# First loads of an eight-core decoder trunk: constants in one transfer, X and the first weights in another order

## The diff under test

Five tables of constants become three things: gains, taps, mask and the bias table are one array of 128 x 81 (one transfer, first on SyncE), and the sinks go behind all of X. The state table is stored so that a partition's row is one piece of 1 KB instead of 8 pieces of 128 bytes, and is issued ahead of weight 4; the one-hot rows are issued ahead of weight 6. Weights 1, 2 and 3 are issued when planes 3, 5 and 7 of tile 0 have landed. Tile 1 of X is issued when plane 7 has landed; tiles 1 and 2 come in four parts of two planes, tiles 3 and 4 in two halves as before. The waits on the tables follow. The amount of arithmetic is the same.

```diff
+X_PARTS = [8, 4, 4, 2, 2]
...
-    GA = cmk("GA", [40], F32)
-    CW = cmk("CW", [24], F32)
+    CST = cmk("CST", [81], F32)
+    GA, CW, CM, RELT = CST[:, 0:40], CST[:, 40:64], CST[:, 64:65], CST[:, 65:81]
...
     def x_ready(ni, m, ti):
-        return {0: ("x%d_%d" % (ti, m // 4 if ti else m),), 1: ("cout_add", m, ti), 2: ("down_add", 0, 2, m, ti),
+        if ni == 0:
+            return ("x%d_%d" % (ti, m * X_PARTS[ti] // NCH),)
+        return {1: ("cout_add", m, ti), 2: ("down_add", 0, 2, m, ti),
                 3: ("o_add", m, ti), 4: ("down_add", 1, 2, m, ti)}[ni]
...
     def gpsimd_program(e):
         pool = Queue(e)
-        e.dma_start(out=OHB[:, :], in_=onehot[:, :]).then_inc(*landed("constp", 0))
-        e.dma_start(out=SCB[:, :, :, :], in_=scT.rearrange("(k p) b t -> p k b t", p=128)).then_inc(*landed("constp", 1))
         for n, piece in enumerate(PIECES):
...
-            if n == 3:
-                pool.wait_ge(*at("x0_7"))
+            if 1 <= n <= 3:
+                pool.wait_ge(*at("x0_%d" % (2 * n + 1)))
+            if n == 4:
+                e.dma_start(out=SCB[:, :, :, :], in_=scT.rearrange("p (k b t) -> p k b t", k=8, b=16)).then_inc(*landed("state_in"))
             if n == 6:
-                pool.wait_ge(*at("x1_1"))
+                pool.wait_ge(*at("x1_3"))
+                e.dma_start(out=OHB[:, :], in_=onehot[:, :]).then_inc(*landed("onehot_in"))
...
     def sync_program(e):
         sp = Queue(e)
-        for i, (dst, src) in enumerate(((GA[:, :], gall[:, :]), (CW[:, :], cwd[:, :]), (CM[:, :], cmask_d[:, :]),
-                                        (RELT[:, :], rel[:, :]), (SNK[0:16, :], sinks[:, :]))):
-            e.dma_start(out=dst, in_=src).then_inc(*landed("const", i))
+        e.dma_start(out=CST[:, :], in_=consts[:, :]).then_inc(*landed("const"))
         xv = xT.rearrange("(k p) c -> p k c", p=128)
         for ti, (c0, c1) in enumerate(T_in):
-            for k in range(NCH if ti == 0 else 0):
-                e.dma_start(out=X[:, k, c0:c1], in_=xv[:, k, c0:c1]).then_inc(*landed("x0_%d" % k))
-            for h in range(2 if ti else 0):
-                e.dma_start(out=X[:, 4 * h:4 * h + 4, c0:c1], in_=xv[:, 4 * h:4 * h + 4, c0:c1]).then_inc(*landed("x%d_%d" % (ti, h)))
+            per = NCH // X_PARTS[ti]
+            if ti == 1:
+                sp.wait_ge(*at("x0_7"))
+            for h in range(X_PARTS[ti]):
+                e.dma_start(out=X[:, per * h:per * (h + 1), c0:c1], in_=xv[:, per * h:per * (h + 1), c0:c1]
+                            ).then_inc(*landed("x%d_%d" % (ti, h)))
+        e.dma_start(out=SNK[0:16, :], in_=sinks[:, :]).then_inc(*landed("sink_in"))
```

More of the change, by code:

```diff
@@ L253, in build_once @@
     xT = dram_in("xT", [D, NT])
-    scT = dram_in("scT", [D, 16, 2])
+    scT = dram_in("scT", [128, 256])
     ck = dram_in("ck", [16, 128, 128])
@@ L257, in build_once @@
     cv = dram_in("cv", [16, 128, 128])
-    gall = dram_in("gall", [128, 40])
-    cwd = dram_in("cwd", [128, 24])
+    consts = dram_in("consts", [128, 81])
     sinks = dram_in("sinks", [16, 1])
-    rel = dram_in("rel", [128, 16])
     onehot = dram_in("onehot", [128, 384])
-    cmask_d = dram_in("cmask", [128, 1])
     wp = dram_in("wp", [len(STORED), 128, 1024])
@@ L314, in cmk @@
         return t
-    GA = cmk("GA", [40], F32)
-    CW = cmk("CW", [24], F32)
+    CST = cmk("CST", [81], F32)
+    GA, CW, CM, RELT = CST[:, 0:40], CST[:, 40:64], CST[:, 64:65], CST[:, 65:81]
     ONES = cmk("ONES", [128], BF16)
     ONESM = cmk("ONESM", [64], BF16)
-    CM = cmk("CM", [1], F32)
     U32 = cmk("U32", [NCH, 66], F32)
     SCB = cmk("SCB", [NCH, 16, 2], BF16)
-    RELT = cmk("RELT", [16], F32)
     EF = cmk("EF", [16], F32)
@@ L411, in bias_rows @@
             bank["bias"] = b
-            pe.wait_ge(*at("constp", 0))
+            pe.wait_ge(*at("onehot_in"))
             pe.wait_ge(*at("rel_hi"))
@@ L747, in scalar_program @@
             elif what == "consts":
-                act.wait_ge(*at("const", 4))
+                act.wait_ge(*at("sink_in"))
                 e.activation(out=NSK[0:16, :], in_=SNK[0:16, :], func=AF.Copy, scale=-1.0).then_inc(*done("minus_sink"))
@@ L764, in scalar_program @@
                     act.wait_ge(*at("gated", *CONV_UNITS[no - 2]))
+                act.wait_ge(*at("const"))
                 act.wait_ge(*at("u", m, ti))
@@ L849, in norm_scale @@
             b = bank["norm", ni, ti]
-            dve.wait_ge(*at("const", 4))
+            dve.wait_ge(*at("const"))
             dve.wait_ge(*at("root", ni, ti))
@@ L972, in vector_program @@
                 if ti == 0:
-                    dve.wait_ge(*at("constp", 1))
+                    dve.wait_ge(*at("state_in"))
                     if m >= 2:
@@ L1197, in make_in_maps @@
     gs = np.stack([g_mix[0], g_ffn[0], g_mix[1], g_ffn[1], g_final], 0)
-    gall = np.ascontiguousarray(gs.reshape(5, 8, 128).transpose(2, 0, 1).reshape(128, 40))
+    gall = gs.reshape(5, 8, 128).transpose(2, 0, 1).reshape(128, 40)
     cw = f(inputs['conv_w'])[0]
-    cwd = np.ascontiguousarray(cw.reshape(3, 8, 128).transpose(2, 0, 1).reshape(128, 24))
+    cwd = cw.reshape(3, 8, 128).transpose(2, 0, 1).reshape(128, 24)
     rel = np.zeros((128, 16), np.float32)
@@ L1230, in make_in_maps @@
     shared = dict(
-        gall=gall, cwd=cwd, sinks=sinks, rel=rel, onehot=onehot, wp=wp,
+        sinks=sinks, onehot=onehot, wp=wp,
     )
@@ L1243, in make_in_maps @@
         m['xT'] = np.ascontiguousarray(rows.T)
-        m['scT'] = np.ascontiguousarray(state_conv[16 * c:16 * (c + 1)].transpose(2, 0, 1))
+        m['scT'] = np.ascontiguousarray(
+            state_conv[16 * c:16 * (c + 1)].transpose(2, 0, 1).reshape(8, 128, 32).transpose(1, 0, 2).reshape(128, 256))
         m['ck'] = np.ascontiguousarray(cache_k[16 * c:16 * (c + 1)])
@@ L1247, in make_in_maps @@
         m['cv'] = np.ascontiguousarray(cache_v[16 * c:16 * (c + 1)])
-        m['cmask'] = np.full((128, 1), 0.0 if c == 0 else 1.0, np.float32)
+        cmask = np.full((128, 1), 0.0 if c == 0 else 1.0, np.float32)
+        m['consts'] = np.ascontiguousarray(np.concatenate([gall, cwd, cmask, rel], 1))
         in_maps.append(m)
```

## The program it belongs to

```python
def rms_norm(x, g):
    xf = x.astype(jnp.float32)
    y = xf * lax.rsqrt(jnp.mean(xf * xf, axis=-1, keepdims=True) + EPS)
    return (y * g.astype(jnp.float32)).astype(x.dtype)

def conv_mixer(h, prev, w_conv_in, conv_w, w_conv_out):
    T = h.shape[1]
    b, c, xi = jnp.split(h @ w_conv_in, 3, axis=-1)
    u = c * xi
    up = jnp.concatenate([prev.astype(u.dtype), u], axis=1)
    v = conv_w[0] * up[:, 0:T] + conv_w[1] * up[:, 1:T + 1] + conv_w[2] * up[:, 2:T + 2]
    y = (b * v) @ w_conv_out
    return y, up[:, -CONV_STATE:]

def trunk(x, ...):
    for i in range(DEPTH):
        h = rms_norm(x, g_mix[i])
        y, st = conv_mixer(h, conv_prev[j], ...)   # layer 0; layer 1: attention
        x = x + y
        x = x + swiglu(rms_norm(x, g_ffn[i]), w_gate[i], w_up[i], w_down[i])
    return rms_norm(x, g_final), ...
```

## The kernel as it stood

| what | us |
|---|---|
| time, median of 3 runs | 1513.54 (1513.01 to 1515.11) |
| the profiled execution's own time | 1511.11 |
| its span on the slowest core (all cores: 1505.6 to 1509.6) | 1509.6 |
| TensorE matmuls busy | 1446.1 (96%) |
| VectorE, ScalarE, GpSimd busy | 650.9, 430.9, 147.9 |
| share of TensorE in the chain that ended last | 91% |
| first plane of X issued | 3.40 |
| first matmul of the convolution | 26.56 |

### Profiler output for the unedited kernel

The page is one execution under the profiler, slowest core; times in us unless marked ns, Lnnn a source line. Parts: engine busy times, 40 slices in busy tenths (PEclk is TensorE's granted clock), DMA queues, the critical chain, the costliest instruction groups (busy, mean ns, idle before and its releaser), DMA issues.

```text
span 1509.6 us, 22882 instructions; the slowest of 8 cores (1505.6 to 1509.6 us)
## 1 busy us (share of the span) xinstructions
PE 1446.1 (96%) x8114; PEld 749.5 (50%) x8114; DVE 650.9 (43%) x1126; ACT 430.9 (29%) x776; POOL 147.9 (10%) x277
## 2 busy tenths in 40 slices
PE   3899999989999999999999999988999999999996
PEld 1345555545555555555556444454555555555553
DVE  1766556722242124322277477762224222422257
ACT  3522223421101110011245678852110111011143
POOL 1000000110000000000001222220000000000000
PEclk9999999999999999999999999999999999999998
DMA  9349322561221212212104988873122222222124
GB/s 202 103 60 146 49 32 29 49 92 27 37 40 31 41 25 41 42 29 42 29 1 72 143 134 134 131 117 48 29 42 43 36 33 38 43 36 40 31 64 181
DMA packets 64076, 95.95 MB, mean 64 GB/s; under 512 B 17088, under 2 KB 33984, under 8 KB 63936
## 3 DMA queue, kind: packets, MB, share of 16 engines
q0 software_dynamic: 47744, 70.96, 31.9%
q1 hardware_dynamic: 16224, 23.54, 6.5%
HBM read 153.16 MB, written 14.30 MB: 111 GB/s over the span
## 4 chain that ended last, share of the span: by engine, by line
PE 91%; DVE 3%; issue 2%; ACT 2%; DMA 1%; SPq 1%; DVEq 0%; ACTq 0%
PE ps L465 43%; PE ps L445 25%; PE ps L428 11%; PE ps L553 7%; DVE H L857 2%; PE ps L615 1%; PE ps L406 1%; PE ps L620 1%; PE ps L580 1%; DMA X<-xT 1%; PE ps L402 1%; PE ps L521 0%; SPq L1114 0%; ACT REC L822 0%; DVE YST L857 0%
## 5 line engine op out<-in xcount | busy, mean ns | idle before, releaser
L465 PE MATMUL ps<-H,WR 128*128 128x448 bf16 (+1 forms) x3520 | 654.4, 347 | 8.0 <-DVE H L857 7.4
L465 PEld LDWEIGHTS ps<-H,WR 128*128 128x128 bf16 x3520 | 340.6, 97 | 320.6 <-issue 14.8
L445 PE MATMUL ps<-SB,WR 128*128 128x448 bf16 (+1 forms) x2080 | 387.2, 347 | 0.0
L902 DVE TENSOR_TENSOR SB<-SG,ps 128x448 bf16<-128x448 f32 (+1 forms) x220 | 133.7, 608 | 510.1 <-PE ps L465 508.5
L715 ACT ACTIVATE SG<-ps 128x448 f32<-128x448 f32 (+1 forms) x220 | 117.3, 533 | 722.0 <-PE ps L465 722.0
L445 PEld LDWEIGHTS ps<-SB,WR 128*128 128x128 bf16 x2080 | 200.8, 97 | 183.5
L1103 POOL DMA_DIRECT2D WR<-wp x266 | 140.7, 530 | 1273.9 <-PE ps L465 602.1
L888 DVE TENSOR_TENSOR X<-X,ps 128x448 f32<-128x448 f32 (+1 forms) x280 | 169.7, 608 | 161.3 <-PE ps L445 160.8
L428 PE MATMUL ps<-H,WR 128*128 128x448 bf16 (+1 forms) x960 | 192.6, 358 | 8.2 <-DVE H L857 7.6
L428 PEld LDWEIGHTS ps<-H,WR 128*128 128x128 bf16 x960 | 93.5, 98 | 106.2 <-issue 22.1
L685 ACT ACTIVATE SQ<-X 128x448 bf16<-128x448 f32 (+2 forms) x160 | 85.5, 566 | 118.4 <-DVE X L888 79.2
(11 more groups left out here) (84 smaller groups left out, 469.0 us busy)
## 6 DMA issues: line engine op xcount, KB each, us to landing
WR<-wp POOLq DMA_DIRECT2D x234, 256.0 KB, 5.3
X<-xT SPq DMA_DIRECT2D x8, 896.0 KB, 19.9
WR<-wp POOLq DMA_DIRECT2D x32, 224.0 KB, 4.1
yT<-YST SPq DMA_DIRECT2D x4, 1792.0 KB, 6.4
Bscr<-REP SPq DMA_DIRECT2D x1, 3072.0 KB, 35.8
X<-xT SPq DMA_DIRECT2D x8, 225.0 KB, 11.0
yT<-YST SPq DMA_DIRECT2D x4, 320.0 KB, 5.3
TB<-Bscr POOLq DMA_DIRECT2D x2, 512.0 KB, 12.6
```

The lines of the kernel that those rows point to most:

```text
L445: mm = e.matmul(ps[:, b, 0:n], lhsT=w[:, k, :], rhs=src[:, k, c0:c1], start=k == 0, stop=k == npl - 1)
L465: mm = e.matmul(ps[:, b, 0:n], lhsT=w[:, k, :], rhs=H[:, k, c0:c1], start=k == 0, stop=k == NCH - 1)
L902: e.tensor_tensor(out=SB[:, jj, c0:c1], in0=SG[:, SG_NO[l, j, ti] % 3, 0:n], in1=ps[:, bank["up", l, j, ti], 0:n], op=ALU.mult).then_inc(* ...
```

## Forecast, written ahead of the run

Only the loads were taken to bound the kernel where the change acts: 8.2 us saved by plane 7 landing earlier, less 0.7 us at tile 1, sum -7.5 us, giving 1506 us, range 1502.5 to 1510.5.

## On the chip

The edit hardly moved the run time (-0.35%).

The changed kernel takes 1508.22 us against 1513.31 us in the same measurement; the ratio of the two is 0.9965, 95% interval 0.9953 to 0.9977. It is faster, by 5.1 us where 7.5 us were forecast. The profiled execution has a span of 1505.1 us on its slowest core.

What follows compares the result with a forecast made beforehand.

Steps and rivals of the forecast that it cites:

- Plane 7, the last of tile 0, at 14.8 us, 8.2 us saved: Start of kernel: 2.45 MB ahead of plane 7 at 250 GB/s land it at 14.8 us instead of 23.0, removing 8.2 us.
- the slow transfers of the first 12 us: Start of transfers: 104 and 142 GB/s while state table and three weights shared the engines, then 250 to 308.
- 0.7 us given back at tile 1: Squares of tile 1: tile 1 and three weights, 2.6 MB, land near 26 us, just in time; 0.7 us taken off.
- the held-back weights: Weights issued later, at the convolution's start: claimed to have 5 us or more to spare.
- The strongest way to the other side: First 12 us slow from the transfers' start itself: 2.45 MB near 18 us, tile 1 near 31, 1512 us; no separate chance.
- Tile 1 held until plane 7 has landed: Issue of tile 1 only at plane 7: named as what could give time back, 0.7 us taken off.
- What is saved ahead of the first products reaches the end: From the convolution's first matmul on, TensorE holds the chain, so time saved ahead of it should reach the end.

## Review

### Why the direction was right and the size too large

**The main cause.** The kernel is 5.1 us faster (1513.31 to 1508.22 us; 7.5 us were forecast) because the first product, the first matmul of the convolution, starts 7.4 us earlier (25.0 to 17.6 us, mean of the cores): the transfer engines no longer move most of the small tables and two more weights ahead of tile 0 of X. With the tables alone changed the first product came 3.4 us earlier and the kernel took 1509.78 us; with the second to fourth weight alone issued later it came 3.4 us earlier as well, and the kernel took 1509.55 us. The 3.4 us of the tables hold an issue of X that is 1.9 us earlier; no run separates the two. It is not 7.4 us in the end because the next stage then waits for the same engines: 2.5 us are given back before TensorE has summed the squares of tile 1 (the sum of tile 1).

**Plane 7, the last of tile 0, at 14.8 us, 8.2 us saved: held, in part by luck.** The last wait of tile 0 ended at 14.0 us on the slowest core, and the first product came 7.4 us earlier in the mean, 9.0 us from slowest core to slowest core; the forecast had read its start from the slowest core. Its terms missed and cancelled: it let 2.45 MB flow from 3.5 us on at 250 GB/s and added 1.5 us until the last signal, for which it had no row. By 14 us 2.2 MB had moved; the first packet started at 2.1 us, the first three slices of 4 us show 78, 176 and 234 GB/s, and the last packet of tile 0 ended at 13.7 us, 0.4 us ahead of the signal. The forecast put the slow transfers of the first 12 us down to small rows and weights. That holds, for they were not slow through the start of the transfers alone: with the tables changed alone, plane 0 landed at 6.1 us beside three weights; with the tables kept and one weight, at 12.9 us, though it was also issued 1.9 us later. The Trainium skill, "DMA: Bandwidth & Descriptors", section Specifications, asks for at least 512 B in a transfer to reach line rate. The trace agrees in direction: packets under 512 B fall from 2288 to 928 in the first 160 us, and with the tables alone changed the slice of 4 to 8 us moved 138 GB/s where the kernel before moved 104, with three weights beside X in both; part of that can be the earlier issue.

**0.7 us given back at tile 1: this is the step that failed; it measured 2.5 us.** The forecast let tile 1 and three weights land together, 2.6 MB at 250 GB/s or 10.4 us after plane 7, just in time for the squares, and gave the held-back weights 5 us or more to spare. TensorE did wait for weight 4 on six of the eight cores (0.7 us in the mean of all) and for the squares of tile 1 on all of them (1.2 us). Three things were wrong in the sum.

- A weight was counted as 256 KB. That is what lands in bf16, and what the trace counts. A piece of the stored weights is 128 x 1024 values in f32, so 512 KB are read (the description ahead of the prediction, 256 KB in f32, has the same mistake). The page of the changed kernel shows it (queue: packets, MB, share of the time of the 16 engines):

```profile
q0 software_dynamic: 46848, 70.96, 32.4%
q1 hardware_dynamic: 15856, 23.54, 6.5%
...
HBM read 153.16 MB, written 14.30 MB: 111 GB/s over the span
```

  The queue of the weights (q0) lands 70.96 MB. From memory 153.16 MB are read, while all queues together move 95.95 MB, of which 14.30 MB are written back: 71.5 MB more are read than land on the core, about the 70.96 MB of the weights once more. What it costs shows in the two queues between 14 and 34 us (X is on q1):

```profile
q1 hardware_dynamic: 1722, 2.92, 51.7%
q0 software_dynamic: 844, 1.34, 45.9%
```

  In its share of the time X went at 282 GB/s (2.92 MB in 51.7% of 20 us), the weights at 146 GB/s by landed bytes.

- About 0.35 of the 0.52 MB of weights 1 and 2 were taken as moved ahead of plane 7. They are issued only at 12.20 and 13.41 us, because planes 3, 5 and 7 land within little more than 2 us of each other, so five weights and not three run beside tile 1.

- The tiles behind tile 1 were taken at nothing. Of the 2.92 MB that the queue of X moved between 14 and 34 us, tile 1 is 1.84 MB; about 1.1 MB belong to later tiles, whose issue starts at 16.9 us.

Put right, an estimate from these rates: tile 1 takes 1.84 MB / 282 GB/s = 6.5 us, five weights 1.31 MB / 146 GB/s = 9.0 us, from 14.0 us on: 29.5 us. The 1.1 MB of later tiles would be 3.9 us more, 33.4 us. Tile 1 was complete at 33.7 us. That the weights cost most of it is shown: without three of them tile 1 was complete at 30.0 us, the sum of tile 1 ended 14.0 us after the first product instead of 16.3, and the kernel took 1505.59 us, near the 1506 us that were forecast. That the later tiles cost something is argued only, as no run held them back.

**The strongest way to the other side came true in one half.** The forecast had named it: a slow start of the transfers that stays, with plane 7 near 18 us, tile 1 landing near 31 us as before, its squares waiting, and 1512 us. Tile 1 landed even later, at 33.7 us, and its squares did wait, though for another reason; but the first part did not come, plane 7 landed at 14.0 us, and only 2.5 us were lost.

**Tile 1 held until plane 7 has landed.** The forecast saw what could be given back in this wait. With the wait alone taken out the kernel took 1510.60 us: tile 1 came 6 us earlier on the slowest core, weights 1, 3 and 4 came late instead, and the sum of tile 1 ended 3.1 us later. So the wait gains. The Trainium skill, "DMA: Bandwidth & Descriptors", section Queues, rings and completion order, says that each engine takes turns between its queues packet by packet. The trace agrees in so far as the weights come later when the queue of X has no gap: without the wait weight 4, issued 0.7 us later, let TensorE go on at 32.87 us instead of 29.87.

**What is saved ahead of the first products reaches the end: held.** The 4.9 us at the sum of tile 1 stand unchanged at the first matmul of the output projection, 190 us later. In the spans of the two profiled executions 4.0 us are left, but that is one execution of each kernel. Over all the executions on record that the ratios use, 21 of the kernel before and 5 of the changed one, the mean span of a core falls from 1509.5 to 1504.2 us, by 5.3 us, and the mean granted clock is 0.9897 and 0.9895. So no loss behind the sum of tile 1 is shown.

### What to carry to other kernels

At the start of a kernel count the transfers by need and by what they cost the engines: small rows and weights that are needed late go behind the first tile, and both were worth the same here, 3.4 us each, the tables together with an earlier issue of X. Then make the same count for the next stage, with the loads that were moved there and those queued behind it; the saving shrinks to what that stage leaves (7.4 to 4.9 us here). A load that casts is counted by the bytes it reads, not by those that land: by bytes read the weights here moved 292 GB/s, an estimate at twice the landed 146, beside the 282 of X.

### What the runs showed of the hardware that was not expected

- A casting load of weights moved 146 GB/s by landed bytes where X, which is not cast, moved 282 GB/s in the same 20 us; a casting load reads twice the bytes that land. The two also differ in the queue that issues them, and no run separates cast and queue.
- A few small tables delay a large transfer more than their size tells: with 200 KB of tables ahead of it or beside it, plane 0 of X landed 9.5 us after its issue (3.41 to 12.93 us) with one weight beside it; with 40 KB ahead of it, 4.6 us after its issue (1.51 to 6.10 us) with three weights beside it.
- Without the wait of tile 1 the granted clock between 34 and 50 us was 0.79 to 0.89 on the eight cores, 0.85 in the mean: a part of these 16 us at 1.2 instead of 2.4 GHz, after TensorE had waited 0.73 to 3.30 us for weight 4. In the changed kernel, with waits of up to 1.63 us for it, it was 0.79 to 1.00, 0.91 in the mean. That the waits bring the clock down is not shown: without weights 3 to 5 TensorE waited for no weight there, and four of the eight cores still had 0.89.
